# A transformer layer on eight Trainium2 cores: the weights of TensorE and of VectorE in one ring and one issue order

### What is the reference?

```python
def _layer(x, xc, c, c_ctx, lp, rope, update_ctx):
    mod = (jax.nn.silu(c) @ lp['w_ada'] + lp['b_ada'])[:, None, :]
    modc = jax.nn.silu(c_ctx) @ lp['w_ada'] + lp['b_ada']
    sh1, sc1, gt1, sh2, sc2, gt2 = jnp.split(mod, 6, axis=-1)
    ...
    h = _modulate(_rms(x, lp['g_pre_mix']), sh1, sc1)
    hc = _modulate(_rms(xc, lp['g_pre_mix']), shc1, scc1)
    y, yc = _token_mixing(h, hc, lp, rope, update_ctx)
    x = x + gt1 * _rms(y, lp['g_post_mix'])
    h2 = _modulate(_rms(x, lp['g_pre_ffn']), sh2, sc2)
    x = x + gt2 * _rms(_peer(h2, lp), lp['g_post_ffn'])
```

### What does the change do?

The 56 units of VectorE (`ada2` and `gt2_dve`) become `fill` units of the one list: SyncE issues them into the same ring, at fixed places among TensorE's units, the first three behind `ckv` unit 5 and the last behind those of the latent attention. A unit now waits for two counters, TensorE's (`unit_done`) and VectorE's (`a_used`). The ring grows from 14336 to 16384 floats (eight units), the two `a_raw` slots go, and a fourth accumulator `acc[:, 3]` takes the sum of section 5. The semaphores of the loads go from 9 to 12. VectorE does its fills at the points `fill_before(unit)`: all that stand ahead of that unit in the list. The late inputs and the subkeys are issued by ScalarE. In `ckv_unit` the whole tiles of both k come first, then the halves of both; in `v_unit` the whole tiles of four k, then the halves of four k. Every DMA keeps its size; no arithmetic is added.

```diff
@@ -45,41 +47,60 @@
 NEXP = 16384
 
 GT2_DVE = 8
-GT2_EARLY, GT2_MID = 2, 3
 GT2_UNITS = KD - GT2_DVE
-
-
-RING = 14336
-W_SEMS = 9
+ADA2 = 48
+FILL = ADA2 + GT2_DVE
+
+
+RING = 16384
+W_SEMS = 12
 
 MOD_GROUPS = 4
+
+
+FILLERS = iter([("fill", i) for i in range(FILL)])
+
+
+def fillers(n):
+
+    return list(islice(FILLERS, n))
+
+
 UNITS = [("ada1", i) for i in range(8)]
 for g in range(MOD_GROUPS - 1):
     UNITS += [("ada1", 8 * g + i) for i in (8, 9, 10)] + [("ckv", 2 * g)] + [("ada1", 8 * g + i) for i in range(11, 16)]
     UNITS += [("ckv", 2 * g + 1)]
-UNITS += [("ckv", 6), ("ckv", 7), ("kpe", 0)]
-
-UNITS += [("ka", i) for i in range(5)] + [("qa", 0), ("qa", 1)]
+UNITS += fillers(3) + [("ckv", 6)] + fillers(3) + [("ckv", 7)] + fillers(4) + [("kpe", 0)]
+
+for i in range(5):
+    UNITS += fillers(3) + [("ka", i)]
+UNITS += [("qa", 0), ("qa", 1)]
 for i in range(3):
-    UNITS += [("ka", 5 + i), ("qa", 2 * i + 2), ("qa", 2 * i + 3)]
+    UNITS += fillers(3) + [("ka", 5 + i), ("qa", 2 * i + 2), ("qa", 2 * i + 3)]
 for i in range(4):
-    UNITS += [("va", i), ("cq", 2 * i), ("cq", 2 * i + 1)]
-UNITS += [("va", 4), ("gate", 0), ("gate", 1), ("gate", 2), ("gate", 3), ("va", 5), ("qb", 0), ("qb", 1), ("qb", 2), ("qb", 3)]
-UNITS += [("va", 6), ("qb", 4), ("qb", 5), ("gate", 4), ("gate", 5), ("va", 7), ("gate", 6), ("gate", 7)]
+    UNITS += fillers(2) + [("va", i), ("cq", 2 * i), ("cq", 2 * i + 1)]
+UNITS += fillers(2) + [("va", 4), ("gate", 0), ("gate", 1), ("gate", 2), ("gate", 3)] + fillers(2) + [("va", 5), ("qb", 0), ("qb", 1), ("qb", 2), ("qb", 3)]
+UNITS += fillers(1) + [("va", 6), ("qb", 4), ("qb", 5), ("gate", 4), ("gate", 5)] + [("va", 7), ("gate", 6), ("gate", 7)]
 NA_GATES = dict(zip((0, 2, 3, 4, 5, 6, 7, 8), range(8, 24, 2)))
 UNITS += [("gate", i) for i in range(8, 24)] + [("wkn", 0), ("wkn", 1)]
 ML_UNITS = [("gate", 24), ("gate", 26), ("gate", 28), ("gate", 30), ("wa", 0), ("wa", 2)]
+ML_FILLERS = (2, 2, 2, 2, 1, FILL, 0)
 for s in range(7):
     if s < len(ML_UNITS):
         name, i = ML_UNITS[s]
         UNITS += [(name, i), (name, i + 1)]
+    UNITS += fillers(ML_FILLERS[s])
     if s >= 3:
         UNITS += [("wv", s - 3)]
 UNITS += [("wb", i) for i in range(4)] + [("wa", i) for i in range(4, 8)] + [("wb", i) for i in range(4, 8)]
 UNITS += [("wo", i) for i in range(16)] + [("wq", i) for i in range(16)] + [("gt2", i) for i in range(GT2_UNITS)]
 AT = {u: n for n, u in enumerate(UNITS)}
 SIZE = {"ada1": 2048, "ckv": 1024, "kpe": 1024, "ka": 2048, "va": 2048, "qa": 2048, "cq": 1536, "gate": 2048,
-        "qb": 1536, "wkn": 2048, "wv": 1024, "wa": 2048, "wb": 2048, "wo": 2048, "wq": 2048, "gt2": 2048}
+        "qb": 1536, "wkn": 2048, "wv": 1024, "wa": 2048, "wb": 2048, "wo": 2048, "wq": 2048, "gt2": 2048, "fill": 2048}
+
+TAKEN = {}
+for u in UNITS:
+    TAKEN[u] = 1 + sum((v[0] == "fill") == (u[0] == "fill") for v in TAKEN)
 
 
...
@@ -90,7 +111,9 @@
         if at + size > RING:
             at = 0
         under = [m for m in range(n) if places[m] < at + size and at < places[m] + SIZE[UNITS[m][0]]]
-        free_after.append(max(under + [n - W_SEMS]) + 1)
+        under += [n - W_SEMS] * (n >= W_SEMS)
+        free_after.append([max([TAKEN[UNITS[m]] for m in under if (UNITS[m][0] == "fill") == fill], default=0)
+                           for fill in (False, True)])
         places.append(at)
         at += size
     return places, free_after
...
@@ -140,9 +155,8 @@
                    ("own_rope", [P, 2, 32], F32), ("swap", [P, P], F32),
                    ("h_own", [P, KD, OWN], F32))
     ring = fixed
-    a_at = region(ring, ("w", [P, RING], F32))
-    acc_at = region(a_at, ("a_raw", [P, A_SLOTS, D], F32))
-    ckv_at = region(acc_at, ("acc", [P, 3, D], F32))
+    acc_at = region(ring, ("w", [P, RING], F32))
+    ckv_at = region(acc_at, ("acc", [P, 4, D], F32))
     kv_at = region(ckv_at, ("ckv_tok", [P, NCH, RANK], F32), ("ckvT", [P, NRC, TC], F32), ("kpT", [P, NKV], F32))
     x_at = region(kv_at, ("kT", [P, PAIRS, NKV], F32), ("val", [P, 3, 1024], F32), ("val_end", [P, 2, 256], F32))
...
@@ -205,12 +219,11 @@
 
     w_ld = [sem(f"w_loaded{i}") for i in range(W_SEMS)]
     unit_done = sem("unit_done")
-    a_ld = [sem(f"ada2_loaded{i}") for i in range(A_SLOTS)]
     u_ld = [sem(f"u_rows_loaded{i}") for i in range(U_SLOTS)]
     v_ld = [sem(f"v_rows_loaded{i}") for i in range(V_SLOTS)]
     x_ld = [sem(f"x_loaded{g}") for g in range(MOD_GROUPS)]
-    (c_ld, const_ld, kt_ld, acc_zero, acc_ld, a_used, g2_ld, g2_used, na_ld, c_stage_ld, subk_ld, out_st) = (sem(n) for n in (
-        "c_loaded", "consts_loaded", "key_tables_loaded", "sums_cleared", "sums_seeded", "ada2_added", "gate2_loaded", "gate2_added",
+    (c_ld, const_ld, kt_ld, acc_zero, acc_ld, a_used, na_ld, c_stage_ld, subk_ld, out_st) = (sem(n) for n in (
...
@@ -243,7 +256,7 @@
 
     def done(unit, i):
 
-        return AT[unit, i] + 1
+        return TAKEN[unit, i]
 
     half = lambda h: slice(OWN * h, OWN * h + OWN)
...
@@ -261,18 +274,12 @@
                 sp.dma_start(M.x_kv[:, ks, :], a["x_kvT"][:, ks, :]).then_inc(x_ld[g], 16)
                 sp.dma_start(M.x_rest[:, ks, :], a["x_restT"][:, ks, :]).then_inc(x_ld[g], 16)
             for n, (name, i) in enumerate(UNITS):
-                if FREE_AFTER[n] > 0:
-                    sp.wait_ge(unit_done, FREE_AFTER[n])
+                by_pe, by_dve = FREE_AFTER[n]
+                if by_pe:
+                    sp.wait_ge(unit_done, by_pe)
+                if by_dve:
+                    sp.wait_ge(a_used, by_dve)
                 sp.dma_start(M.w[:, PLACE[n]:PLACE[n] + SIZE[name]], a[name][i]).then_inc(w_ld[n % W_SEMS], 16)
-                if (name, i) == ("wa", 0):
-
-                    sp.wait_ge(na_pv, PAIRS)
-                    for t in ("g1", "scale2", "gate2", "xo"):
-                        sp.dma_start(m[t][:, :, :], a[t]).then_inc(c_stage_ld, 16)
-                    sp.dma_start(M.gt2_rows[:, :], a["b_gt2"]).then_inc(c_stage_ld, 16)
-                if (name, i) == ("wa", 7):
-                    sp.wait_ge(ml_pv, MPAIRS)
-                    sp.dma_start(M.subk[:, :, :], a["subk"]).then_inc(subk_ld, 16)
             sp.wait_ge(out_ok, 1)
             sp.dma_start(a["out"], M.out[:, :, :]).then_inc(out_st, 16)
             sp.wait_ge(out_st, 16)
...
@@ -283,20 +290,7 @@
             pool.wait_ge(acc_zero, 1)
             pool.memset(M.kpe[:, :], 0.0).then_inc(kpe_zero, 1)
 
-            pool.dma_start(M.acc[0:1, :, :].rearrange("p s n -> p (s n)"), a["b_ada2"]).then_inc(acc_ld, 16)
-            for u in range(ADA2):
-                if u in ADA2_AFTER:
-                    pool.wait_ge(unit_done, done(*ADA2_AFTER[u]))
-                if u >= A_SLOTS:
-                    pool.wait_ge(a_used, u - A_SLOTS + 1)
-                pool.dma_start(M.a_raw[:, u % A_SLOTS, :], a["ada2"][u]).then_inc(a_ld[u % A_SLOTS], 16)
-            pool.wait_ge(a_used, ADA2)
-            for u in range(GT2_DVE):
-                if u:
-                    pool.wait_ge(g2_used, u)
-                pool.dma_start(M.a_raw[:, 0, :], a["gt2_dve"][u]).then_inc(g2_ld, 16)
-
-
+            pool.dma_start(M.acc[0:1, 0:3, :].rearrange("p s n -> p (s n)"), a["b_ada2"]).then_inc(acc_ld, 16)
             def gather(t, slots, ld, src):
                 pool.indirect_dma_start(slots[t % len(slots)][:, :], None, a[src],
...
@@ -447,6 +441,11 @@
                     gate_copy(2)
 
 
+            act.wait_ge(na_pv, PAIRS)
+            for t in ("g1", "scale2", "gate2", "xo"):
+                act.dma_start(m[t][:, :, :], a[t]).then_inc(c_stage_ld, 16)
+            act.dma_start(M.gt2_rows[:, :], a["b_gt2"]).then_inc(c_stage_ld, 16)
+
             for c in range(MPAIRS):
                 if c % 2:
                     act.wait_ge(unit_done, done("wkn", c // 2))
@@ -468,6 +467,8 @@
                     act.wait_ge(ml_t, s)
                     act.activation(M.ml_pT[:, (s - 1) % 2, :, :], psf[:, 2560:2560 + TC].rearrange("p (c n) -> p c n", n=P), ACT.Copy
                                    ).then_inc(ml_pT, 1)
+            act.wait_ge(ml_pv, MPAIRS)
+            act.dma_start(M.subk[:, :, :], a["subk"]).then_inc(subk_ld, 16)
             act.wait_ge(gate_ok, 4)
             act.activation(M.sg[:, :, :, :], M.sg[:, :, :, :], ACT.Sigmoid).then_inc(sig_ok, 1)
...
@@ -534,19 +535,21 @@
             dve.reciprocal(M.xrs[:, :], M.xroot[:, :]).then_inc(xrs_ok, 1)
             dve.wait_ge(xrs_ok, 1)
 
-            def ada2(u):
-                k, s = u % KD, u // KD
-                dve.wait_ge(a_ld[u % A_SLOTS], 16 * (u // A_SLOTS + 1))
+            taken = [0]
+
+            def fill(u):
+                k, section = u % KD, u // KD
+                n = AT["fill", u]
+                dve.wait_ge(w_ld[n % W_SEMS], 16 * (n // W_SEMS + 1))
                 if u:
                     dve.wait_ge(a_used, u)
```

(83 more changed lines are left out.)

### What did one profiled run look like?

The page is one execution under the profiler, slowest core; times in us unless marked ns, Lnnn a source line. Parts: engine busy times, 40 slices in busy tenths (PEclk is TensorE's granted clock), DMA queues, the critical chain, the costliest instruction groups (busy, mean ns, idle before and its releaser), DMA issues.

```text
span 1195.5 us, 9681 instructions; the slowest of 8 cores (1188.2 to 1195.5 us)
## 1 busy us (share of the span) xinstructions
PE 975.3 (82%) x4001; PEld 424.5 (36%) x4001; DVE 425.4 (36%) x707; ACT 107.9 (9%) x232; POOL 156.0 (13%) x191
## 2 busy tenths in 40 slices
PE   0668869999999999999999649778886777777775
PEld 0223323454433333445583113133333333333322
DVE  4722324434333031422221012753444443344433
ACT  4201110210000000321110011100000000000001
POOL 2000000001000000000000000052323323232310
PEclk9778979999999999999999998767879998998897
DMA  9999999877999799996988999979999999999996
GB/s 291 345 330 338 340 336 332 270 232 248 337 342 307 242 299 345 334 344 225 321 267 267 345 347 329 345 240 341 343 333 338 347 330 343 343 331 342 345 329 231
DMA packets 55371, 376.43 MB, mean 315 GB/s; under 512 B 6672, under 2 KB 7584, under 8 KB 12960
## 3 DMA queue, kind: packets, MB, share of 16 engines
q0 software_dynamic: 26528, 192.97, 47.3%
q1 hardware_dynamic: 27216, 181.17, 45.0%
q10 hardware_dynamic: 1584, 1.68, 0.5%
HBM read 375.27 MB, written 0.52 MB: 314 GB/s over the span
## 4 chain that ended last, share of the span: by engine, by line
DMA 51%; PE 42%; DVE 4%; ACT 1%; POOL 1%; issue 1%; SPq 0%; ACTq 0%; DVEq 0%
DMA u<-peer_u,idx 26%; PE ps L856 9%; PE ps L941 8%; DMA w<-ada 6%; PE ps L898 5%; DMA w<-wo 5%; PE ps L983 5%; DMA v<-peer_v,idx 3%; DMA a_raw<-gt_dve 3%; DMA w<-ckv 3%; DMA x_rest<-x_restT 2%; PE ps L1110 2%; PE ps L1140 2%; DVE u L814 1%; DMA a_raw<-ada 1%; DMA w<-gt 1%
## 5 line engine op out<-in xcount | busy, mean ns | idle before, releaser
L814 DVE SCALAR_TENSOR_TENSOR u<-u,ps 128x1024 f32<-128x1024 f32 x128 | 151.3, 1219 | 226.3 <-DMA u<-peer_u,idx 225.6
L1252 PE MATMUL ps<-h_hi,ident_r 128*128 128x512 f32 x256 | 127.0, 496 | 92.1 <-DVE u L814 91.1
L542 DVE SCALAR_TENSOR_TENSOR acc<-a_raw,c,acc 128x2048 f32<-128x2048 f32 x48 | 112.7, 2348 | 165.1 <-DMA a_raw<-ada 164.4
L1262 PE MATMUL ps<-v,wz 128*64 128x512 f32 x512 | 138.4, 666 | 5.1 <-DMA v<-peer_v,idx 4.6
L1252 PEld LDWEIGHTS ps<-h_hi,ident_r 128*128 128x128 f32 x256 | 55.0, 215 | 177.2 <-DVE u L814 168.8
L1253 PE MATMUL ps<-h_lo,ident_r 128*128 128x512 f32 x256 | 114.5, 447 | 0.0
L941 PE MATMUL ps<-x_kv,w 128*128 128x448 f32 x256 | 97.6, 541 | 0.0
L301 POOL DMA_INDIRECT u<-peer_u,idx x64 | 60.0, 937 | 263.6 <-DVE idx L782 175.9
L983 PE MATMUL ps<-w,x_kv 128*128 128x512 f32 x192 | 90.8, 609 | 0.0
L856 PE MATMUL ps<-w,h_own 128*64 128x512 f32 (+1 forms) x384 | 83.8, 579 | 0.0
L301 POOL DMA_INDIRECT v<-peer_v,idx x64 | 59.9, 936 | 161.8 <-PE ps L1262 152.0
(11 more groups left out here) (243 smaller groups left out, 744.7 us busy)
## 6 DMA issues: line engine op xcount, KB each, us to landing
a_raw<-ada POOLq DMA_DIRECT2D x48, 1024.0 KB, 10.9
w<-ada SPq DMA_DIRECT2D x32, 1024.0 KB, 23.7
w<-gate SPq DMA_DIRECT2D x32, 1024.0 KB, 11.6
w<-wo SPq DMA_DIRECT2D x16, 1024.0 KB, 19.5
w<-wq SPq DMA_DIRECT2D x16, 1024.0 KB, 15.5
w<-ka SPq DMA_DIRECT2D x8, 1024.0 KB, 23.6
w<-qa SPq DMA_DIRECT2D x8, 1024.0 KB, 8.6
w<-va SPq DMA_DIRECT2D x8, 1024.0 KB, 13.9
```

The source lines that it names most:

```text
L542: dve.scalar_tensor_tensor(M.acc[:, s, :], M.a_raw[:, u % A_SLOTS, :], M.c1[:, k:k + 1], M.acc[:, s, :], ALU.mult, ALU.add).then_inc(a_use ...
L814: dve.scalar_tensor_tensor(rows, rows, 1.0, psf[:, 512 * b:512 * b + 1024], ALU.mult, ALU.mult, accum_out=M.dots[:, t, j:j + 1]).then_inc( ...
L1252: pe.matmul(out, pick, M.h2_hi[:, j, :], start=True, stop=False)
L1262: last = pe.matmul(ps[half(h), j, :], M.wz[:, t, :], v_slot[t % V_SLOTS][:, at:at + 512], start=(t == 0), stop=(t == OWN - 1))
```

### How long did it take before?

| | |
|---|---|
| time, median of 3 runs | 1198.22 us (1198.13 to 1199.49) |
| profiled execution | 1197.62 us; span of its slowest core 1195.5 us |
| busy TensorE / VectorE / ScalarE / GpSimd | 975.3 / 425.4 / 107.9 / 156.0 us |
| DMA | 376.43 MB, mean 315 GB/s; q0 (GpSimd's) 192.97 MB, q1 181.17 MB |
| chain that ended last | DMA 51%, TensorE 42%, VectorE 4% |
| on it | `w<-ada` 6%, `w<-wo` 5%, `a_raw<-gt_dve` 3%, `w<-ckv` 3%, `u<-peer_u` 26% |

### Faster or slower?

Change in run time: -3.4%.

| | before | after |
|---|---|---|
| time, median | 1198.85 us | 1157.98 us |
| ratio, 95% interval | | 0.9658, [0.964, 0.9677] |
| span of the slowest core in the profiled execution | 1195.5 us | 1155.9 us |
| mean DMA rate over the span | 315 GB/s | 326 GB/s |

What follows compares the result with a forecast made beforehand. Up to the latent units loading was taken to bind the kernel, and TensorE's own work after the change. Gains of 24 (front), 12 (`wo` waits) and 9 (grouping) sum to 45 us, giving 1153 us, range 1130 to 1178.

Steps and rivals of the forecast that it cites:

- The front: Up to the latent units: thirteen units moved behind `ckv` unit 5 remove TensorE's idle time there, a gain of 24 us.
- The displaced bytes: Key stage: the 40 us of moved transfers fit where DMA share is 0.84, leaving 16% to fill; no loss counted.
- The tail: At `wo`: loads kept running in one ordered ring shorten three waits like the 19.18 us one, 12 us in all.
- The grouping: Value and latent units: fewer changes of tile size, about 0.19 and 0.15 us each, give 8 and 1 us.
- The other side: One ring: unsummed fills hold up TensorE's weights, 40 us of transfer return as `wo` waits; 1206 us; slower given 0.06.

### Why was the prediction right in sum and wrong in three of its terms?

**The main cause.** Up to the end of the output projection every version has to move the same bytes. The kernel before did it in 708.5 us at 307 GB/s, the kernel after in 667.6 us at 326: the products are 217.5 and 217.6 MB. The 41 us are idle time of the DMA engines, as far as the two digits of the share go: at a share of 0.91 they idle 9% of 708.5 = 64 us, at 0.97 3% of 667.6 = 20 us. Busy time of the kernel before over that stretch:

```profile
0.00:708.50 708.50, 615.27 (x2707) 268.82 (x2707) 218.96 (x243) 85.80 (x175) 36.10 (x63) 0.95 0.91 307
```

To fill those idle stretches two things are needed at once. TensorE must begin its long busy part early, so the units of VectorE must stand behind the front; and in that busy part there must be something to load and room for it, which the shared ring with fills between the weights gives. Both were tried apart on a second chip, where the kernel before took 1210 us with a median span of its cores of 1202, and the kernel after 1171 with 1165. The kernel after with eleven of VectorE's units put back in front, ring, grouping and all else kept, ended `wo` 25 to 30 us later. It took 1215 us, but two cores at a low clock set that time; the six others had spans of 1188 to 1198, so it was 4 to 14 us better than before. The kernel before with VectorE's units held back, but in their own queue with two slots, began `kpe` at 176.7 us, as early as the kernel after, and still took 1202 us, 8 better than before. Whether its two slots or its placement of VectorE's sums were to blame is not settled. Neither the place alone nor the ring alone carries the gain of some 37 us. Other parts were taken back alone: without the grouping the cores' spans were 12.0 us longer, with seven ring units in place of eight 11.5. The three semaphores more for the loads, 12 in place of 9, were not tried apart from the ring.

**The front: 24 us forecast, 38.8 measured.** The prediction moved thirteen transfers out of the front and counted TensorE's idle time there as the gain. To show that loads bind, it also said that TensorE waits 31.07 us for one latent unit. That is a misreading: 31.07 us is the piece of the chain that belongs to the transfer, and TensorE was busy for 21.2 of them (before, core 5):

```profile
146.26:177.33 31.07, 21.16 (x110) 7.66 (x110) 7.93 (x10) 1.45 (x4) 1.71 (x4) 0.72 0.99 337
```

The whole front, from 60 us to the start of `kpe`, before (core 5) and then after (core 3):

```profile
60.00:213.20 153.20, 125.85 (x590) 46.70 (x583) 47.79 (x49) 10.33 (x21) 8.44 (x16) 0.84 0.99 336
```

```profile
60.00:173.20 113.20, 108.61 (x590) 45.43 (x583) 32.48 (x43) 12.33 (x28) 0.00 (x0) 0.98 1.00 340
```

Idle time falls from 27.4 to 4.6 us, 22.8 less: that is the forecast 24. But the same 590 matmul records also take 17.2 us less, at a granted clock of 0.98 instead of 0.84. Core 5 had the lowest clock of the eight; by the medians of all cores idle time falls from 28.2 to 4.5 us and busy time from 122.8 to 109.4, 23.7 and 13.4 us. So the missing 15 us are busy time, which the prediction left out without a reason. Most of the time at the lower of the clock's two levels, 1.2 GHz, is gone with the waits. The Trainium skill, "TensorE: Matmul & The Clock Gate", Part 1, says that "the default state is throttled, and activity releases the throttle"; by that rule, the trace agrees, since the clock rose in the stretch where the busy share rose from 82% to 96%. A small part of the busy time saved is the grouping. With whole and half tiles mixed again in the kernel after, TensorE was busy for 116.2 us of the 120 from 60 us on, instead of 113.7, and `kpe` began only 0.9 us later, because it waited less. Waits are not all that sets the clock: in that same run one core was granted 0.77 and then 0.81 while it was busy for 56.6 and 59.5 of 60 us, beside others at 0.94 and 1.00. The lower clock of a stretch with waits has to be counted as time to be won, not only its idle time.

**The displaced bytes: nothing forecast, a loss of 10.0 us measured.** The prediction saw a DMA share of 0.84 in the key stage, and took 16% of it as room. Over the whole stage before, from the first key unit to the values, core 5, it was this:

```profile
225.40:340.10 114.70, 114.70 (x348) 55.44 (x347) 44.34 (x24) 7.74 (x12) 8.44 (x16) 1.00 0.87 286
```

That is 13% of 114.7 or 15 us of idle DMA time, while 40 us of transfers were moved behind the front. The stage from `kpe` to the values grew from 126.9 to 136.9 us, with the DMA engines at 1.00 all through it. TensorE, which had not idled there before, idled 6.2 us on core 3, nearly all of it in waits for key weights, and was busy for 3.2 us longer at a clock of 0.97 instead of 1.00. With eleven of the units early again, on the second chip, the stage took 129.9 us on the two cores that lost the least clock, against 137.0 in the kernel after.

**The tail: 12 us forecast, 1.3 measured.** The prediction let freed DMA time and a queue without waits for the attentions shorten three waits for `wo`, which it sized by pieces of the chain like the 19.18 us one. These pieces, too, hold TensorE's work. What TensorE waited from the end of latent attention to the end of `wo` is this, before (core 5) and after (core 3; total us, times, longest us):

```profile
PE ps L856 <- DMA w<-wo: 18.2, 16, 1.6
```

```profile
PE ps L845 <- DMA w<-wo: 17.5, 16, 1.7
```

There were 18.2 us to win in all, in sixteen short waits, and they stayed. The stretch took 78.3 us before and 77.0 after. What is there when TensorE comes to the tail is limited by the ring, not by idle time of the DMA engines: they are at 0.87 in the 60 us ahead of it, with a full ring. One more slot of 1.05 MB is 3.0 us at 346 GB/s. With the ring of the kernel after cut back to seven units, the tail grew by 3.2 us. That slot did more elsewhere, 11.5 us in all by the spans: with seven units TensorE waited 9.2 us for `ka` and 5.0 for `ada` weights up to 640 us, with eight 6.2 and 2.7 (core 4). The prediction did not count that at all. Late inputs in ScalarE's queue were not tried alone.

**The grouping: 9 us forecast, 8.4 measured** in the value stage, from 143.8 to 135.4 us, and with the grouping undone the value stage took 8.4 us more. The prediction had sized it from the rows at 0.19 us for a change of tile size one way and some 0.15 the other, 8 us in the values and 1 in the latent units. Per unit that gives 4 x 3.35 = 13.40 against 12.38 us measured. The Trainium skill, "TensorEngine Tiling (Array Packing)", Key Properties, says that a change of tiling mode drains the engine. The trace fits that, with 2.77 us for three whole tiles behind half tiles and 2.58 behind whole ones. The 1 us of the latent units was not seen: with the grouping undone `kpe` began 0.9 us later, within the spread of the cores.

**The other side** was that a fill that VectorE had not summed would hold up TensorE's weights, and that the displaced transfer would come back as waits for `wo`. In 60 to 640 us of the kernel after SyncE did wait for VectorE, beside its waits for TensorE:

```profile
SPq L282 <- PE ps L845: 141.5, 64, 11.2
...
SPq L281 <- DVE acc L546: 40.4, 12, 10.1
```

These 40.4 us cost little as far as the DMA engines show it, since what had been issued kept them at 0.99 to 1.00 up to 340 us and at 0.87 or more in the stretches behind it, and the waits for `wo` did not grow. What did starve the DMA engines for a while, in a variant with eleven of VectorE's units early, was a row of three latent units and `kpe` with no fill between them: the share fell to 0.39 in 180 to 220 us on a core at full clock. No cost of it was seen at the end: with and without that row, the cores that lost the least clock had spans of 1188 us.

That the sum came near, 45 against 41 us, is luck: the front's missing 15 us stood against 10 us in the keys and 11 in the tail. The mechanism of the front and of the grouping was right; that the displaced bytes would find room and that `wo` would be waited for less was wrong.

### What carries over to other kernels?

Multiply the mean DMA rate by the time up to the last load-bound stage: where the bytes are fixed, only idle time of the DMA engines can be won, and the question is which stretch of compute has room to load ahead in. Work that can wait goes behind the stretch that is bound by loads and between the weights of the stretch that is bound by compute, in a ring deep enough for both. Add the clock to the idle time when a starved front is priced. And ask for an engine's own waits before a DMA piece of the chain is taken for idle time: 31.07 us on the chain held 9.9 of idle TensorE.

### What did the runs show of the hardware that was not expected?

Taking starvation away gave 13.4 us of shorter matmul time on top of 23.7 us of idle time (medians of the cores), most of it by the clock, 0.98 instead of 0.84 on the cores shown. One ring slot of 1.05 MB in eight was worth 11.5 us of 1171, of which only 3.2 were in the tail. Two chips moved 338 and 336 GB/s (medians of the cores) with full DMA engines in the same stretch of the same kernel, and the kernel took 1158 and 1171 us on them; whether that is the whole difference is not shown. The clock is not the same for all cores: in one execution two cores were granted 0.81 in 120 to 180 us while busy for 59.5 of 60 us, and another core 1.00. SyncE's queue alone moved 346 GB/s while GpSimd's was silent, more than the 331 to 340 that both moved in the front of the kernel before; the Trainium skill, "DMA: Bandwidth & Descriptors", Issuing engines are not separate DMA queues, says that all issuers share the same 16 engines, and this row agrees:

```profile
600.00:640.00 40.00, 30.92 (x140) 9.37 (x136) 5.09 (x7) 1.32 (x4) 0.00 (x0) 1.00 1.00 346
```
